# Where the bias rows and the residual join the sums of a mixture-of-experts layer

## What was changed

`add_row` is called in the sixth expert (n = 5) and `add_h` in the eighth (n = 7), both in the part that is written out ahead of the loops. The calls in the first two of the last four experts are gone. The functions themselves are as they were.

```diff
+BIAS_AT, RESIDUAL_AT = 5, 7
...
             for n in range(WRITTEN * UNROLL):
-                expert(n, n % UNROLL, n // UNROLL, first=n == 0, second=n == 1)
+                expert(n, n % UNROLL, n // UNROLL, first=n == 0, second=n == 1,
+                       rows=add_row if n == BIAS_AT else add_h if n == RESIDUAL_AT else None)
...
             for q in range(UNROLL):
                 expert(rounds * EXPERTS + (EXPERTS - UNROLL + q), q, rounds * bodies + (bodies - 1),
-                       rows=(add_row, add_h, None, None)[q], final=q == UNROLL - 1, final_body=True)
+                       final=q == UNROLL - 1, final_body=True)
```

## The computation

```python
D_MODEL, SEQ, N_EXPERTS, TOP_K = 1024, 256, 32, 4
D_FF = D_MODEL

def moe_ffn(x, w_router, b_router, w1, b1, w2, b2):
    # top-4 of 32 experts for each of the 256 tokens; gates = softmax of the four
    ...
        h = (xb @ w1[e] + b1[e]).astype(jnp.float32)
        h_glu = jnp.minimum(h[:, :D_FF], SWIGLU_LIMIT)
        h_lin = jnp.clip(h[:, D_FF:], -SWIGLU_LIMIT, SWIGLU_LIMIT)
        act = (h_glu * jax.nn.sigmoid(SWIGLU_ALPHA * h_glu) * (h_lin + 1.0)).astype(xb.dtype)
        return act @ w2[e] + b2[e]
    ...
    # y[token] = sum over its experts of gate * output

def reference(...):
    ...
    # h: the input plus the mixer of attention and gated linear attention
    h = h + moe_ffn(rms_norm(h, ffn_norm_g[l]), w_router[l], b_router[l],
                    w1[l], b1[l], w2[l], b2[l])
    return rms_norm(h, final_norm_g)
```

## Baseline

| what | value |
|---|---|
| time, median of 3 runs | 1059.65 us (1057.33 to 1059.96) |
| the profiled execution | 1057.77 us, its span 1056.0 us |
| TensorE (PE) busy | 988.4 us, 94% |
| DMA | 421.50 MB, mean 399 GB/s |
| chain that ended last | PE 65%, DMA 29% |
| matmuls of the first layer, L1641 | 460.7 us busy; 33.0 us idle before, for ring<-in_w_dram |
| matmuls of the second layer, L1685 | 219.7 us busy |
| VectorE, ScalarE busy | 223.9 us, 119.0 us |

### Its profile

One profiled execution on the slowest core, in us unless ns is written; L12 is line 12 of the kernel. 1 busy time (PEld: TensorE's weight loads), 2 busy tenths in 40 slices (PEclk: granted clock), 3 DMA queues, 4 the chain that ended last, 5 costly groups with the idle time before them and its releaser, 6 DMA issues.

```text
span 1056.0 us, 13569 instructions
## 1 busy us (share of the span) xinstructions
PE 988.4 (94%) x5863; PEld 439.8 (42%) x5863; DVE 223.9 (21%) x525; ACT 119.0 (11%) x235; POOL 16.6 (2%) x19
## 2 busy tenths in 40 slices
PE   7999999999999998899898999889999898999996
PEld 5745544444444443334333433334333343433442
DVE  1786341111111111111111111011111111101112
ACT  1055130000000000000000000000000000000002
POOL 0010110000000000000000000000000000000000
PEclk9999999999999999999999999999999999999999
DMA  9917869999999999999999999999999999999994
GB/s 357 270 42 319 367 239 431 426 426 422 428 426 434 433 429 429 433 429 434 429 434 429 434 429 433 431 433 429 433 432 432 431 432 433 425 430 426 427 423 185
DMA packets 25233, 421.50 MB, mean 399 GB/s; under 512 B 4176, under 2 KB 4688, under 8 KB 6800
## 3 DMA queue, kind: packets, MB, share of 16 engines
q1 hardware_dynamic: 25200, 421.01, 94.6%
HBM read 419.95 MB, written 1.05 MB: 399 GB/s over the span
## 4 chain that ended last, share of the span: by engine, by line
PE 65%; DMA 29%; ACT 2%; DVE 2%; issue 1%; POOL 1%; SPq 0%; POOLq 0%; DVEq 0%
PE bank L1641 30%; DMA ring<-in_w_dram 29%; PE bank L1685 14%; PE bank L1555 4%; PE bank L1205 3%; PE bank L1543 3%; PE bank L1667 1%; PE bank L1446 1%; PE bank L1277 1%; ACT work L623 1%; PE bank L1374 1%; PE bank L1471 1%; PE bank L1601 1%; PE bank L1246 1%; DMA col<-in_columns_dram 1%
## 5 line engine op out<-in xcount | busy, mean ns | idle before, releaser
L1641 PE MATMUL bank<-ring,work 128*64 128x512 f32 x2016 | 460.7, 609 | 33.2 <-DMA ring<-in_w_dram 33.0
L1641 PEld LDWEIGHTS bank<-ring,work 128*64 128x64 f32 x2016 | 176.7, 139 | 297.1 <-issue 242.2
L1685 PE MATMUL bank<-ring,work 128*64 128x512 f32 x992 | 219.7, 595 | 14.9 <-ACT work L623 14.9
L1089 DVE TENSOR_SCALAR work<-bank 128x512 f32<-128x512 f32 x31 | 21.4, 692 | 687.6 <-PE bank L1641 687.6
L1685 PEld LDWEIGHTS bank<-ring,work 128*64 128x64 f32 x992 | 68.9, 137 | 145.8 <-issue 127.5
L620 ACT ACTIVATE work<-work 128x512 f32<-128x512 f32 x31 | 19.7, 634 | 501.8 <-DVE work L1089 501.8
L1555 PE MATMUL bank<-work 64*128 64x512 f32 x256 | 63.6, 615 | 0.7 <-ACT work L655 0.7
L1543 PE MATMUL bank<-work,tok 128*128 128x64 bf16 x992 | 51.3, 197 | 0.0
L1543 PE MATMUL bank<-work 128*128 128x64 bf16 x496 | 50.0, 197 | 0.0
L1543 PEld LDWEIGHTS bank<-work,tok 128*128 128x128 bf16 x992 | 48.8, 116 | 0.0
L1543 PEld LDWEIGHTS bank<-work 128*128 128x128 bf16 x496 | 36.5, 116 | 24.8 <-issue 24.8
(11 more groups left out here) (221 smaller groups left out, 505.2 us busy)
## 6 DMA issues: line engine op xcount, KB each, us to landing
ring<-in_w_dram SPq DMA_DIRECT2D x60, 4096.0 KB, 29.8
ring<-in_w_dram SPq DMA_DIRECT2D x67, 2048.0 KB, 16.4
ring<-in_w_in_dram SPq DMA_DIRECT2D x8, 1168.0 KB, 15.9
ring<-in_w_dram SPq DMA_DIRECT2D x6, 1024.0 KB, 29.8
work<-in_w_dram SPq DMA_DIRECT2D x2, 2048.0 KB, 14.7
ring<-in_w_out_dram SPq DMA_DIRECT2D x2, 1024.0 KB, 10.7
ring<-in_w_out_dram SPq DMA_DIRECT2D x1, 2048.0 KB, 16.8
h<-in_x_dram SPq DMA_DIRECT2D x2, 512.0 KB, 4.2
```

The source lines that it names most:

```text
L1089: nc.vector.tensor_scalar(glu, bank[2][:, :], LIMIT, None, ALU.min).then_inc(S.glu_ready, 1)
L1641: last = mm(bank[(2, 5)[g]][j * CAP:(j + 1) * CAP, :], xg[:, k * CAP:(k + 1) * CAP], of_group(chunk[:, r, :], g, j), start=False, stop=k = ...
L1685: last = mm(bank[6][j * CAP:(j + 1) * CAP, :], hidT[:, r, s * CAP:(s + 1) * CAP], chunk[:, r, j * 512:(j + 1) * 512], start=s == 0 and r == 0,
```

## On the chip

The kernel needs nearly the same time, 0.21% less.

| | before | after |
|---|---|---|
| median of 14 runs each | 1058.01 us (1055.86 to 1059.96) | 1055.81 us (1054.82 to 1057.80) |
| ratio, 95% interval | | 0.9979 (0.9971 to 0.9987) |
| the profiled execution, its span | 1057.77 us, 1056.0 us | 1055.04 us, 1053.3 us |
| instructions | 13569 | 13569 |

The change brings 0.21%, or 2.2 us (1.4 to 3.1 us by the ends of the interval). All lines of the changed file are one higher: L1641 is now L1642.

A forecast was written before the change was run, and what follows sets the result against it. The saturated weight stream was taken to bound the end: of 9.5 us leaving TensorE's chain, about 2 us remain, perhaps 3 at 432 GB/s. That gave 1057.4 us, range 1055.2 to 1060.0 us.

The forecast's parts named there:

- within 0.3%: Whole kernel: time changes by no more than 0.3% either way, chance 0.65; faster by over 0.3% had 0.28.
- 4.8 us per expert, 9.5 us in all, leave the tail: 29th and 30th expert: without bias and residual steps, TensorE's chain loses about 4.8 us each, 9.5 us together.
- they cost nothing in the sixth and eighth expert: Sixth and eighth expert: TensorE needs 26.3 us, transfers 29.1 us, so the moved steps add no time.
- The forecast way to the other side: Sixth and eighth expert: later slot release pauses the stream a few us, end about 1062 us; slower, chance 0.07.
- the last chunks land when they did: End of the weight stream: transfers are saturated until 1034 us, so the last chunks arrive no earlier.
- the landing term: In the last expert, last first-layer chunks land about 1030.3 us; first layer ends 1032.1 to 1032.9 instead of 1034.25 us.

## Review

### Why the prediction was right, and where two of its terms were off

The prediction was 1057.4 us on a base of 1059.65 us, 2.2 us less, with "within 0.3%" as the likeliest outcome. Measured were 1055.81 against 1058.01 us, 2.2 us less (1.4 to 3.1 us) and 0.21%. The absolute figure was 1.6 us too high because the base, a median of three runs, was.

Below, the tail is the stretch from the first matmul behind the last wait for weights in the loops, near 912 us, to the output of the last expert. Late rows stand in the 29th and 30th expert as before, early rows in the sixth and eighth. Half clock is 1.2 GHz, TensorE's lower level.

**The main cause.** The time moves so little because the weights' stream ends when it did. The rows cost TensorE 9.5 us in the last four experts, and most of it, 7.1 us, now goes into waits for weights there. With a stream that ends some 22 us earlier, because only a quarter of each chunk of the 29th expert is loaded, the same move brings 1059.61 - 1049.37 = 10.2 us (9.3 us by the two ratios to the kernel before); with the stream as it is, 2.2 us.

**That 4.8 us per expert, 9.5 us in all, leave the tail: right.** With the short stream the tail took 134.16 us with late rows and 124.80 us with early ones.

**That they cost nothing in the sixth and eighth expert: right.** Leaving both steps out altogether gave 1055.49 us, the changed kernel 1055.81 us, a difference that lies within the intervals. Between 275 and 354 us the stream runs at 429 GB/s before and after, and TensorE comes later to waits that exist anyway. The forecast way to the other side, a pause of the stream as slots come free later, didn't occur.

**That the last chunks land when they did: right in kind.** The changed kernel stands idle for weights six times in the tail, for 5.3 us, the last time 1.19 us in the last expert. With only one of the two steps moved TensorE already waits there.

**That the tail shortens by 1.4 to 2.1 us by the landing of the last chunk of the first layer at 427 GB/s: off, too large for this pair of traces.** The tail shrank by 0.7 us, from 132.59 to 131.88 us. The wait that set the end was one chunk earlier, for the third chunk of the last expert, and it ended 113.92 us after the last wait of the loops: 23 chunks of 2.097 MB, 423 GB/s. Two chunks of matmuls, 7.14 us, followed it.

The 9.5 us can be accounted for: the changed kernel with the short stream, which has the same matmuls and also starts its tail at half clock, took 124.80 us, so the full stream takes back 131.88 - 124.80 = 7.1 us (5.3 us of waits, and an estimated 6 x 0.25 = 1.5 us because each wait breaks a row of matmuls). Another 8.83 - 7.14 = 1.7 us is half clock at the start of the tail, and 0.7 us is left.

The time to the last wait was 114.06 and 114.07 us in two more kernels, those with one step moved and with no steps, and 112.85 us in a fourth, with early rows and some extra matmuls in the loops; that tail took 130.81 us, 1.8 us less than before. So one trace differs from the others by 1.1 to 1.2 us, which is most of what was forecast. Why the stream landed earlier there stays open.

**What the prediction left out: TensorE's clock.** In six traces 46 of 56 waits of 2.4 to 3.6 us in the loops were followed by matmuls partly at 1.2 GHz (32 in 8.6 to 8.8 us, not 7.14 us), and none of the 47 waits of 0.2 to 2.2 us was. The Trainium skill ("TensorE: Matmul & The Clock Gate", section "HAM oscillation — how this bites in real kernels") describes this: a wait for the next weights throttles the array, and the next tile starts cold. The traces agree in part: 2.51 us and then 8.83 us, but not at every tile as in the kernel described there, for after slow matmuls the next wait was 0.8 to 1.5 us and was followed by full clock. Inside the loops this costs nothing: the waits in the kernel before end at 854.17, 883.31 and 912.47 us, 29.1 to 29.2 us apart, with slow matmuls in between or without.

But where the slow matmuls follow the last wait before the tail, the kernel with late rows has nothing to hide them in: its tail was 134.16 us in the one trace where that was so (with the short stream), 132.59 and 132.61 us in the two where it wasn't. The changed kernel hides them in its waits: 131.88 us with them and 5.3 us of waits, 132.02 us without them and 7.1 us of waits in the kernel with no steps, 132.01 us in the one with one step moved. The fourth, at 130.81 us, is the exception told above. By the difference 134.16 - 131.88 the gain in such executions would be some 2.3 us, not 0.7 us; no pair of traces with the full stream shows it.

Seven 128x128 matmuls ahead of the second pair of chunks in each expert of the loops, with unused output, removed the stretches at half clock in the loops. They made the kernel before a little faster, ratio 0.9989 (0.9980 to 0.9997), and with them the place of the rows made no difference that could be measured (0.9989 and 0.9993).

**So the size may have come out right partly because two errors offset each other**: the landing term too large by about 1 us in this pair of traces, the clock's term missing. That is argued from single traces. How the 2.2 us divide between them is not settled. The share of untraced executions in which the tail starts at half clock isn't known (without the extra matmuls, both traces with both steps moved and one of the two with both late), and the changed kernel with the extra matmuls was slower (0.9993, against 0.9979 without) than either term explains.

### What to carry to other kernels

Where the matmuls and a saturated stream are close to each other (here 26.3 and 29.1 us per expert), work taken out of TensorE's tail is worth only the slack up to the landing of the last chunks, here 2.2 of 9.5 us: count bytes from the last wait to the last chunk before counting matmuls. To see what such a move saves without that limit, shorten the stream and measure it again. A place where an engine is ahead of a wait that it will meet anyway is free for extra work, and in these traces a stretch at half clock cost time only where no wait followed that could absorb it.

### What the runs showed of the hardware

- The stretches at half clock came mostly in a rhythm of the kernel's own: a wait of 2.5 us, slow matmuls that take 1.5 to 1.7 us longer, hence a next wait of mostly 0.8 to 1.0 us, full clock, hence 2.5 us again. In 10 of 56 cases the matmuls behind a long wait ran at full clock, and the next wait was 2.5 us again. Putting matmuls ahead of that wait in each expert of the loops (seven in the code, 14 instructions of together 1.83 us in the timeline) left waits of at most 0.8 us there, took all slow stretches behind them away and raised the mean granted clock of the execution from 0.985 to 0.998.
- In the front part, which is the same code in both kernels, the same first groups of matmuls took a time that differed between executions. The timeline of TensorE, before and then after:

```profile
10.51 4.64 PE L1205 MATMUL bank<-ring,work 128*128 128x32 f32 x10
14.94 2.67 PE L1205 MATMUL bank<-work,ring 128*128 128x256 f32 x8
17.44 2.33 PE L1205 MATMUL bank<-ring,work 128*128 128x32 f32 x10
```

```profile
10.25 3.87 PE L1206 MATMUL bank<-ring,work 128*128 128x32 f32 x10
13.95 1.89 PE L1206 MATMUL bank<-work,ring 128*128 128x256 f32 x8
15.68 2.33 PE L1206 MATMUL bank<-ring,work 128*128 128x32 f32 x10
```

  This alone puts 1.5 us between two executions (17.44 - 10.51 = 6.93 us against 15.68 - 10.25 = 5.43 us), the larger part of the 2.1 us by which the two traces differ at the last wait of the loops. The Trainium skill says in "TensorE: Matmul & The Clock Gate", section "What's actually happening", that the number of slow matmuls at a kernel's start varies from run to run. The times differ here as well, but the granted clock reads 1.00 from 10 to 15 us in both traces, so they don't show that the clock is the cause. Two single traces can't tell a change of 2 us from that.
